# The first weights and the first two tiles of a two-layer mixer kernel, taken in another order

### What is the reference?

```
for l in range(DEPTH):                                   # DEPTH = 2
    hn = rmsnorm(x, pre_norm[l])
    proj = jnp.einsum('bsd,dc->bsc', hn, w_in[l])        # 1024 -> 3072
    b_a, c_a, h_a, z_a = four slices of 512 columns
    u_b, z_b           = two slices of 512 columns
    y_a = b_a * causal_depthwise_conv3(c_a * h_a, conv_w[l], conv_b[l]) * silu(z_a)
    y_b = multiscale_pool(u_b, w_pool[l], pool_scale[l]) * silu(z_b)
    out = jnp.einsum('bsc,cd->bsd', concat(y_a, y_b), w_out[l])
    x = x + rmsnorm(out, post_norm[l])
```

### What was edited?

- In `first_block()`, block 0 is now written for tiles 0 and 1 together: U, C, H and ZB are used for tile 0, then for tile 1, then BP, AZ and AB of both. The three transposes of tile 1 stand behind BU, AC and AH of tile 0.
- The first two weight pieces are issued behind the norms of two parts, and wait for the third load of x in place of the first. The later pieces stand between the norms of the other parts: all three parts of tile 1 are normalised ahead of the first projection.
- GB stands ahead of the warm-up matmuls, whose count is changed (20 + 40 + 8 + 12 + 10 + 4 to 24 + 10 + 16 + 12 + 24).
- LW is three transfers of two pieces each, in both layers; the last (Z, B) has a semaphore `d_wc` of its own, on which AZ waits. `d_wa` now covers C and H alone, so SP's loads for tile 2 wait for less.

```diff
     def first_block():
         group(("BU", 0, 0, 0))
-        put(("PQ", 0, 2, 1), ("PR", 0, 2, 1))
+        put(("TR", 0, 0, 1))
         group(("AC", 0, 0, 0))
-        put(("TR", 0, 0, 1))
+        put(("TR", 0, 1, 1), *[("UH",) + b for b in following.pop(0)])
         group(("AH", 0, 0, 0))
-        put(("XT", 0, 2, 1), ("TR", 0, 1, 1), ("AT", 0, 0, 0))
+        put(("TR", 0, 2, 1), ("AT", 0, 0, 0))
         group(("BZ", 0, 0, 0))
+        group(("BU", 0, 0, 1))
+        group(("AC", 0, 0, 1))
+        group(("AH", 0, 0, 1))
+        put(("AT", 0, 0, 1))
+        group(("BZ", 0, 0, 1))
+        group(("BP", 0, 0, 0))
         group(("AZ", 0, 0, 0))
-        put(("TR", 0, 2, 1), *[("UH",) + b for b in following.pop(0)])
-        group(("BP", 0, 0, 0))
+        put(*[("UH",) + b for b in following.pop(0)])
+        group(("BP", 0, 0, 1))
+        group(("AZ", 0, 0, 1))
         group(("AB", 0, 0, 0))
+        group(("AB", 0, 0, 1))
...
-    put(("WM", 0, 20, 0), ("GB", 0, 0, 0), ("LQ", 0, Q_U, 0), ("LQ", 0, Q_C, 0))
+    put(("GB", 0, 0, 0), ("WM", 0, 24, 0))
     early(1, 0)
-    put(("WM", 0, 40, 0))
     early(0, 0)
-    put(("LQ", 0, Q_H, 0))
+    put(("LQ", 0, Q_U, 0), ("LQ", 0, Q_C, 0))
     early(2, 0)
     early(3, 0)
...
-    put(("LP", 0, 0, 0), ("LQ", 0, Q_ZB, 0), ("LQ", 0, Q_Z, 0), ("LQ", 0, Q_B, 0))
+    put(("TR", 0, 1, 0), ("WM", 0, 10, 0), ("TR", 0, 0, 0), ("WM", 0, 16, 0), ("LQ", 0, Q_H, 0), ("LP", 0, 0, 0))
     early(0, 1)
+    put(("TR", 0, 2, 0), ("WM", 0, 12, 0), ("TR", 0, 3, 0), ("WM", 0, 24, 0), ("LQ", 0, Q_ZB, 0))
+    early(1, 1)
+    put(("LQ", 0, Q_Z, 0), ("LQ", 0, Q_B, 0))
+    early(2, 1)
     put(("LW", 0, 1, 0))
-    early(1, 1)
...
                     if kind == "LQ":
                         if b == Q_U:
-                            e.wait_ge(d_x[0][1], 16)
+                            e.wait_ge(d_x[0][2], 16)
...
                         e.dma_start(out=win_sb[b][:, 4:6, :, :], in_=w_in[l, b, :, 4:6, :, :]).then_inc(d_wb[b], 16)
                         if l > 0:
+                            e.wait_ge(group_done, nG[("AH", l - 1, b, NT - 1)])
+                        e.dma_start(out=win_sb[b][:, 0:2, :, :], in_=w_in[l, b, :, 0:2, :, :]).then_inc(d_wa[b], 16)
+                        if l > 0:
                             e.wait_ge(group_done, nG[("AB", l - 1, b, NT - 1)])
-                        e.dma_start(out=win_sb[b][:, 0:4, :, :], in_=w_in[l, b, :, 0:4, :, :]).then_inc(d_wa[b], 16)
+                        e.dma_start(out=win_sb[b][:, 2:4, :, :], in_=w_in[l, b, :, 2:4, :, :]).then_inc(d_wc[b], 16)
```

More of the change, by code:

```diff
@@ L174, in first_block @@
         group(("BU", 0, 0, 0))
-        put(("PQ", 0, 2, 1), ("PR", 0, 2, 1))
+        put(("TR", 0, 0, 1))
         group(("AC", 0, 0, 0))
-        put(("TR", 0, 0, 1))
+        put(("TR", 0, 1, 1), *[("UH",) + b for b in following.pop(0)])
         group(("AH", 0, 0, 0))
-        put(("XT", 0, 2, 1), ("TR", 0, 1, 1), ("AT", 0, 0, 0))
+        put(("TR", 0, 2, 1), ("AT", 0, 0, 0))
         group(("BZ", 0, 0, 0))
+        group(("BU", 0, 0, 1))
[4 more added lines that the diff above has]
+        group(("BP", 0, 0, 0))
         group(("AZ", 0, 0, 0))
-        put(("TR", 0, 2, 1), *[("UH",) + b for b in following.pop(0)])
-        group(("BP", 0, 0, 0))
+        put(*[("UH",) + b for b in following.pop(0)])
+        group(("BP", 0, 0, 1))
+        group(("AZ", 0, 0, 1))
         group(("AB", 0, 0, 0))
+        group(("AB", 0, 0, 1))
     put(("LX", 0, 0, 0), ("LX", 0, 0, 1), ("UH",) + blocks[0])
-    put(("WM", 0, 20, 0), ("GB", 0, 0, 0), ("LQ", 0, Q_U, 0), ("LQ", 0, Q_C, 0))
+    put(("GB", 0, 0, 0), ("WM", 0, 24, 0))
     early(1, 0)
-    put(("WM", 0, 40, 0))
     early(0, 0)
-    put(("LQ", 0, Q_H, 0))
+    put(("LQ", 0, Q_U, 0), ("LQ", 0, Q_C, 0))
     early(2, 0)
     early(3, 0)
-    put(("TR", 0, 1, 0), ("WM", 0, 8, 0), ("TR", 0, 0, 0), ("WM", 0, 12, 0), ("TR", 0, 2, 0), ("WM", 0, 10, 0))
-    put(("TR", 0, 3, 0), ("WM", 0, 4, 0))
-    put(("LP", 0, 0, 0), ("LQ", 0, Q_ZB, 0), ("LQ", 0, Q_Z, 0), ("LQ", 0, Q_B, 0))
+    put(("TR", 0, 1, 0), ("WM", 0, 10, 0), ("TR", 0, 0, 0), ("WM", 0, 16, 0), ("LQ", 0, Q_H, 0), ("LP", 0, 0, 0))
     early(0, 1)
+    put(("TR", 0, 2, 0), ("WM", 0, 12, 0), ("TR", 0, 3, 0), ("WM", 0, 24, 0), ("LQ", 0, Q_ZB, 0))
+    early(1, 1)
+    put(("LQ", 0, Q_Z, 0), ("LQ", 0, Q_B, 0))
+    early(2, 1)
     put(("LW", 0, 1, 0))
-    early(1, 1)
-    due.append([5, ("LP", 0, 1, 0)])
-    due.append([5, ("LW", 0, 2, 0)])
-    due.append([7, ("LW", 0, 3, 0)])
-    due.append([9, ("LO", 0, 0, 0)])
-    due.append([12, ("LO", 0, 1, 0)])
+    due.append([6, ("LP", 0, 1, 0)])
+    due.append([8, ("LW", 0, 2, 0)])
+    due.append([10, ("LW", 0, 3, 0)])
+    due.append([14, ("LO", 0, 0, 0)])
+    due.append([17, ("LO", 0, 1, 0)])
     third = norms_of(0, 2)
@@ L207, in plan_stages @@
     put(("LX", 0, 0, 2), ("LG", 0, 1, 0))
-    for j in range(NJ):
-        if j == 0:
-            first_block()
-        else:
-            block(0, j, 0, [], third[j - 2] if j >= 2 else [])
+    first_block()
+    for j in range(1, NJ):
+        block(0, j, 0, [], third[j - 2] if j >= 2 else [])
         block(0, j, 1, out[0:4] if j == NJ - 1 else [], third[2] if j == NJ - 1 else [], first=True)
@@ L336, in build_nc @@
         d_wa = [sem(f"d_wa{j}") for j in range(NJ)]
+        d_wc = [sem(f"d_wc{j}") for j in range(NJ)]
         d_wb = [sem(f"d_wb{j}") for j in range(NJ)]
@@ L530, in weights @@
                         e.wait_ge(d_wa[j], 16 * (l + (j > 0)))
+                    elif q == Q_Z:
+                        e.wait_ge(d_wc[j], 16 * (l + (j > 0)))
                     elif q == Q_U:
```

### Where does the old version spend its time?

One profiled execution on the slowest core, in us unless ns is written; L12 is line 12 of the kernel. 1 busy time (PEld: TensorE's weight loads), 2 busy tenths in 40 slices (PEclk: granted clock), 3 DMA queues, 4 the chain that ended last, 5 costly groups with the idle time before them and its releaser, 6 DMA issues.

```text
span 485.6 us, 9636 instructions; the slowest of 8 cores (484.3 to 485.6 us)
## 1 busy us (share of the span) xinstructions
PE 472.0 (97%) x2617; PEld 256.9 (53%) x2650; DVE 330.0 (68%) x492; ACT 193.7 (40%) x416; POOL 188.1 (39%) x350
## 2 busy tenths in 40 slices
PE   8699999999999999999999999999999999999995
PEld 6555555455554444555555565555555444455552
DVE  3365578767866666877676778667677567666765
ACT  4553334354334433553343434334443433333334
POOL 4452234444424533443244335425543343232121
PEclk9999999999999999999999999999999999999999
DMA  7999996490101003016999688312241122101114
GB/s 192 196 164 174 215 191 81 104 257 11 45 1 23 17 8 65 2 33 105 143 135 153 92 133 129 57 56 66 86 67 44 23 65 66 43 3 44 45 45 173
DMA packets 36918, 43.08 MB, mean 89 GB/s; under 512 B 29025, under 2 KB 29153, under 8 KB 35458
## 3 DMA queue, kind: packets, MB, share of 16 engines
q0 software_dynamic: 3744, 17.04, 23.6%
q1 hardware_dynamic: 33122, 25.43, 21.3%
HBM read 44.23 MB, written 8.39 MB: 108 GB/s over the span
## 4 chain that ended last, share of the span: by engine, by line
PE 93%; DMA 4%; issue 1%; DVE 1%; ACT 0%; DVEq 0%; POOL 0%; SPq 0%; ACTq 0%; POOLq 0%
PE bank L559 68%; PE bank L624 23%; DMA win<-w_in 3%; PE bank L605 1%; DMA x_sb<-x_in 1%; PE bank L575 0%; DVE x_sb L830 0%; ACT c L664 0%; DVE og L817 0%; ACT squares L692 0%; DVE c L753 0%; POOL win L851 0%; DVEq L477 0%; DVE y L807 0%; DVE ch L742 0%
## 5 line engine op out<-in xcount | busy, mean ns | idle before, releaser
L559 PE MATMUL bank<-xs,win 128*128 128x384 bf16 (+5 forms) x1912 | 350.4, 338 | 3.3 <-DMA win<-w_in 2.9
L559 PEld LDWEIGHTS bank<-xs,win 128*128 128x128 bf16 x1920 | 187.5, 98 | 154.2 <-issue 5.2
L624 PE MATMUL bank<-wout,y 128*128 128x512 bf16 (+1 forms) x503 | 118.2, 379 | 1.3
L921 POOL TENSOR_TENSOR y<-c,sz 128x384 bf16<-128x384 f32 (+2 forms) x40 | 43.1, 1077 | 160.1 <-DVE c L760 143.1
L817 DVE TENSOR_TENSOR og<-bank,gpost 128x512 f32<-128x512 f32 (+1 forms) x66 | 45.3, 689 | 54.4 <-ACT squares L692 54.1
L624 PEld LDWEIGHTS bank<-wout,y 128*128 128x128 bf16 (+1 forms) x528 | 51.6, 98 | 57.9 <-issue 0.3
L692 ACT ACTIVATE squares<-bank 128x512 bf16<-128x512 f32 (+1 forms) x66 | 39.2, 594 | 90.5 <-PE bank L624 90.3
L664 ACT ACTIVATE c<-ch,par_sb 128x384 f32<-128x384 f32 (+2 forms) x40 | 29.2, 730 | 112.5 <-DVE ch L742 112.4
L753 DVE SCALAR_TENSOR_TENSOR c<-ch,par_sb,c 128x384 f32<-128x384 f32 (+2 forms) x80 | 51.6, 645 | 21.2 <-ACT c L664 16.4
L729 DVE SCALAR_TENSOR_TENSOR xt<-x_sb,pre,gpre 128x1024 bf16<-128x1024 f32 x32 | 40.9, 1281 | 10.9 <-POOL pre L874 8.9
L685 ACT ACTIVATE sz<-bank 128x384 f32<-128x384 f32 (+2 forms) x80 | 39.5, 502 | 14.9 <-PE bank L559 14.4
(11 more groups left out here) (49 smaller groups left out, 213.4 us busy)
## 6 DMA issues: line engine op xcount, KB each, us to landing
x_sb<-x_in SPq DMA_DIRECT2D x16, 512.0 KB, 10.2
o<-x_sb SPq DMA_DIRECT2D x15, 512.0 KB, 2.8
...
win<-w_in POOLq DMA_DIRECT2D x6, 256.0 KB, 14.3
...
```

What stands on the lines that cost most here:

```text
L559: mm = e.matmul(b[:, f:w], lhsT=win_sb[j][:, q, k, :], rhs=xs_of(l, i)[:, k, f:w], start=(k == 0), stop=(k == KC - 1))
L624: mm = e.matmul(bank[0:rows, :], lhsT=y_of(l, i)[:, k, at:at + rows], rhs=wout_sb[:, h, k, :], start=(k == order[0]), stop=(k == order[-1]))
L921: e.tensor_tensor(out=y_of(l, i)[:, b, fo:w], in0=c_sb[n % 2][:, fo:w], in1=sz_sb[z % 3][:, fo:w], op=ALU.mult).then_inc(ya_done, 1)
```

### How long did it take before?

| | |
|---|---|
| median of 3 runs | 486.53 us (486.31 to 486.81) |
| profiled execution, its own time | 487.11 us |
| its span on the slowest core (core 6) | 485.6 us |
| spans of the eight cores | 484.3 to 485.6 us |
| PE busy | 472.0 us, 97% of the span |
| VectorE, ScalarE, GpSimd busy | 330.0, 193.7, 188.1 us |
| mean granted TensorE clock of the cores | 0.994 to 0.999 |

### What was predicted before the run?

PE, with 93% of the chain, was taken as the bound, gains showing only in the opening: level mark 29.47 less BZ's end at 29.2 gave 0.3 us, 486.2 us on the median; range 484.2 to 487.9.

### What happened to the run time?

Change in run time: -0.4%.

The changed kernel takes 484.60 us (median of 12 runs, 484.01 to 486.18) where the kernel before, on the same chip, takes 486.64: the ratio is 0.996, 95% interval 0.995 to 0.997, 1.5 to 2.4 us faster. The profiled execution took 484.2 us in all. In some executions, of either kernel, the cores of a die show a lower granted clock and the time is up to a fifth longer: medians are taken over all executions, ratios and their intervals over those without this.

A forecast was written before the change was run, and what follows sets the result against it.

The forecast's parts named there:

- Where the time lies: Any win or loss must show as an earlier or later end of the opening; no PE wait matters after 29.02 us.
- the likeliest case: Opening as summed, clock drop included: 0.3 us faster, 486.2 us on the median, chance 0.40.
- rival B: Opening: no clock drop on slow cores, U at 18.5 to 20, BZ ends at 27.8; -1.7 us, 484.8, chance 0.25.
- E: Opening: x alone is the cheaper load, H and ZB land 1.5 us sooner, no drop; -3.0 us, 483.5, chance 0.10.
- its own signs: Opening: wrong if C (22.5) or H (24.4) lands a us or more off, or tile 1's first transpose holds PE.
- The step that failed: Landing of the pieces: same set needed for H, engines full, so H stays at 24.4 and ZB at 25.8 us.
- The 1.9 us for a piece alone in the queue: Weight queue in the opening: a piece alone takes 1.9 us, so C lands one piece before H, at 22.5.
- The last x: Loads of tile 1: the third part of x lands at 20 to 22 us instead of 24.1.
- Issue of U and its lag: First weight piece: issued at 9.8 us, 4.0 later, after a load of x; first packet taken at 14.4.
- my bounds of 2.3 and 4.6: Weight queue: lag in us from U's issue to its first packet, putting that packet between 12.1 and 14.4 us.
- The drop of the clock: Opening: PE idles 2.9 us from 17.1 to 20.0 and the clock falls, costing 1.7 us less 0.3 hidden.
- Rival C: Opening: U lands late, at 21.6, and becomes the bound; BZ ends at 31.0, +1.5 us, 488.0, chance 0.20.

The follow-up runs named there:

- the four kernels of the table: Run on one chip: kernel before with 40 warm-ups (0.9982) or later pieces late (1.008); changed kernel with pieces behind H and later transposes (0.9971), or unedited (0.9952).
- the kernel with U at 14.4 us: Changed kernel with U and C issued behind the norms of all four parts of tile 0: 489.01 us, ratio 1.0036.

### Why was the prediction right or wrong?

- **Where the time lies: right.** The gain was made before 27 us and came out of the waits for U, C and Z and the lower clock; behind it PE has no wait of 0.15 us or more on any core, block 1 included. The split of the later loads was priced at nothing and is worth nothing (0.9959 without it).
- **Size: wrong, and with it the likeliest case.** I forecast 0.3 us and put 0.40 on that case; measured are 2.0, inside the stated range. It is the size of rival B (1.7, chance 0.25), reached by parts of both B and E. B had the clock and the time but kept H at 24.4, E had the sooner landings by another cause; that the time lies near B's is in part luck. By its own signs the forecast was wrong: C and H landed 2.4 and 3.1 us away, and tile 1's transposes held PE.
- **The step that failed: "What must be down for H is the same set as before ... and the engines were full. I keep H at 24.4 and ZB at 25.8."** Full engines were nearly right (92 and 85% of the time to ZB's landing). But what they moved before H and ZB landed was not only that set: on core 6 of the kernel before, 0.55 MB was for later. H came at 21.3 and ZB at 22.8 (over the eight cores 21.6 and 23.1, against 23.3 and 24.9 before). C followed (forecast 22.5, measured 20.1), and U (20.0, 17.6). My E named cheaper x as the cause; on this pair of cores x is cheaper by 0.6 us and the weights cost the same 7 us per MB, so most of it is that fewer bytes are ahead of the piece waited for. What makes them fewer is told by the four kernels of the table: the later issue of the later pieces, and x ahead of the weights. The share of full engines can't tell needed from early bytes; the totals to a landing can. The 1.9 us for a piece alone in the queue was taken from landings of the kernel before; in the changed kernel ZB follows H by 1.5 us.
- **The last x: too late.** Forecast 20 to 22 us, measured 16.0.
- **Issue of U and its lag.** Forecast at 9.8, measured at 10.8: not the load held it (down at 8.5 us on that core) but the norm of the halo on GpSimd. The first packet of the weights came in the stretch from 13 to 14 us, 3.1 us after the issue, between my bounds of 2.3 and 4.6. The Trainium skill's figure for the whole fixed cost, about 2.0 us ("DMA: Bandwidth & Descriptors", "Anatomy of one DMA — SWDGE (gpsimd) path"), is below each lag that was seen beside x. The same section puts most of it at the landing and little at the start, so the prediction misread it as a lag up to the first packet.
- **The drop of the clock: wrongly taken in.** I let PE idle 2.9 us ahead of U. U came 2.4 us sooner, the last transpose of tile 0 stood at 16.81 instead of 15.92, and the 24 warm-ups ran into BU: on core 5 there is no idle time between them. I had them end at 17.1 and gave them no worth; taking out the last 36 warm-ups costs about half of the gain.
- **Not foreseen: the norm chain as the next bound of the slowest core.** The two waits of 0.31 and 0.42 us for scaled parts are its mark. I took the third part to be ready at 24 to 26 us; it was, at 24.4, but PE was there at 24.3.
- **Rival C, U becoming the bound,** did not happen here and is real: the kernel with U at 14.4 us is it, 3.6 us of idle time and slower than before. The hole behind x is one cause there, the slower pace of the weights behind it another, which is not explained.
- **Slips that change nothing in the sum.** Behind BZ the prediction counts five projections of tile 1 as the rest of block 0; there are six (its 11.1 us fits all eight). Z is needed four projections later, not five. Core 6, which rival C compares with the slowest core, is itself the slowest, and C's 488.0 lies just outside the range that is said to take in nearly all of it.
